# A decoder layer on eight cores: the adaLN modulation product in row form, computed during the first FFN

## The chip, the cores and the metric

The kernel runs on all eight cores of one Trainium2 chip. Each core takes 1024 of the 8192 tokens, and the 128 tokens before them as a halo, through the whole layer; every core loads all weights. The time is the device time of the slowest core, in microseconds (us).

## The reference, cut to what matters

```python
def modulate(h, shift, scale):
    return h * (1 + scale) + shift

mod = (silu(c) @ w_ada + b_ada).reshape(B, 9, 1, D)       # c: (1, 2048), w_ada: (2048, 9*2048)

h = modulate(rms_norm(x, g_ffn1), mod[:, 0], mod[:, 1])
x = x + 0.5 * mod[:, 2] * swiglu(h, w_ffn1_gu, w_ffn1_down)          # D_FF = 5632

h = modulate(rms_norm(x, g_mix), mod[:, 3], mod[:, 4])
u_pool, q, k, v, ga, gb = split(h @ w_in)
y_pool = multiscale_pool(u_pool, pool_mix, pool_scale) @ w_pool_up
y_attn = swa_sink_attention(q, k, v, ...) @ w_attn_up
x = x + mod[:, 5] * ((sigmoid(ga) * y_pool + sigmoid(gb) * y_attn) @ w_o)

h = modulate(rms_norm(x, g_ffn2), mod[:, 6], mod[:, 7])
x = x + 0.5 * mod[:, 8] * swiglu(h, w_ffn2_gu, w_ffn2_down)
```

There is one conditioning vector c for all tokens, so `mod` is nine vectors of 2048 numbers: a product of one row with a matrix of 2048 by 18432.

## The kernel before

The residual x lies in SBUF as `xT` (fp32, channels on partitions, 16 chunks of 128 channels by 1152 tokens), its normed form as `hT` (bf16). The program goes through these stages: the products ada 0 and ada 1; a norm; FFN1; a norm; the mixer (projections q, k, v; attention; pooling; a merge stage); a norm; FFN2. Instructions stand on each engine in the order in which the Python code makes them: PE (TensorE), ACT (ScalarE), DVE (VectorE), POOL (GpSimd) and SP (SyncE) each run their own queue in order, and semaphores tie them together.

**Weights** come in slabs of one size (128 partitions of 4096 bf16 numbers) through `Ring`: six slots, of which two may be used in the FFN phases only. All slabs stand in one list, in the order in which they are used. A DMA for the next slab of the list is put in POOL's queue as soon as `done` or `retire` gives a slot back, and there it waits until the last matmul that read that slot is through. `tile_phase` says to which phase a slab belongs.

**ada.** `compute_mod(i, cbs)` makes vector i of `mod` in eight pieces `cb` of 256 columns, one slab each. A piece is 2 times 16 matmuls with the slab as the stationary side (128x128) and one column of silu(c), `sc`, as the moving side, into a column of PSUM bank 7. After the eighth piece DVE adds the bias (L341) and `finish_mod` derives what the norms and gates need. Where the pieces stand: ada 0 and 1 before the first norm; ada 2, 3 and 4 in `hook1` at the end of FFN1's iterations, four pieces after each of iterations 0 and 1, and one after each of 2 to 17; ada 5 in the second norm, between its reciprocals (L364) and its scaling (L379); ada 6 and 7 in attention, one piece per block; ada 8 in the third norm.

**norm**: ACT squares the 16 chunks (L368), PE sums them with a matrix of ones, ACT takes a root (L362), DVE the reciprocal (L364), an optional hook follows, then DVE scales each chunk (L379) and ACT adds the shift (L383).

**ffn**: 22 iterations of 256 columns of D_FF, and two more for what is left. An iteration `gi` holds the slabs g and u of its own columns and d, the down slab of `gi - 2`. Six units of 16 matmuls with g and 16 with u alternate with eight down units each (two matmuls a unit), ACT makes silu (L413), DVE the product (L415) and the update of `xT` (L432). All three slots are given back in the order g, u, d behind the last unit, then comes the hook.

**The merge stage** alternates `stage_gu(mp)`, which holds four slabs (ga, gb, pu, au), and `stage_down(mp - 1)`, which holds one, w_o. It has four slots. Its updates are shared by DVE (L811), ACT (L804) and POOL (L807).

Every matmul is recorded at one line, L326, and every slab's DMA at L271.

Of the kernel before, what the change touches and what calls it, by code (L numbers as in the profile page):

```python
# [120 lines left out]
def build_program(debug=False):  # L121
# [27 lines left out]
    def kview(w):  # L149
        return w.rearrange("(kc p) n -> p kc n", p=128)  # L150
# [7 lines left out]
    with contextlib.ExitStack() as es:  # L158
# [80 lines left out]
        class Ring:  # L239
# [12 lines left out]
            @staticmethod  # L252
            def tile_phase(tag):
                if tag[0] == "ada":
                    return "f1" if tag[1] <= 4 else "mix"
                return "f1" if tag[0] == "f1" else ("f2" if tag[0] == "f2" else "mix")
# [73 lines left out]
        def compute_mod(i, cbs=range(8)):  # L330
            for cb in cbs:
                sl, sr = W.pop(("ada", i, cb), [(v3(16, 256), kview(w_ada)[:, :, i * D + cb * 256: i * D + (cb + 1) * 256])])
                t = v3(16, 256)(sl)
                for mm in range(2):
                    ch = cb * 2 + mm
                    mm_group(banks[7][:, ch:ch + 1],
                             [(t[:, kc, mm * 128:(mm + 1) * 128], sc[:, kc:kc + 1]) for kc in range(16)],
                             [sr, R["sc"]], bres[7])
                W.retire()
                if cb == 7:  # L340
                    S.op("dve", lambda e, i=i: e.tensor_tensor(out=mod[:, i * 16:(i + 1) * 16], in0=banks[7][:, 0:16],  # L341
                                                                in1=bada[:, i * 16:(i + 1) * 16], op=ALU.add),
                         reads=[bres[7], R["par"]], writes=[R["mod"]])
                    finish_mod(i)
# [121 lines left out]
        def program():  # L466
# [13 lines left out]
            S.op("dve", lambda e: e.memset(epsb[:, 1:2], float(64 * EPS)), writes=[R["ones"]])  # L480
            S.op("act", lambda e: e.activation(out=sc, in_=c_v, func=AF.Silu), reads=[R["par"]], writes=[R["sc"]])
            for k in range(3):
# [5 lines left out]

            pend = [(i, cb) for i in (2, 3, 4) for cb in range(8)]

            def hook1(gi):
                n = 4 if gi < 2 else 1
                for _ in range(n):
                    if pend:
                        i, cb = pend.pop(0)
                        compute_mod(i, [cb])
# [6 lines left out]
            W.set_phase("mix")  # L503
            norm(1, 3, 0, TT, TB1, mid_hook=lambda: compute_mod(5))
            if debug:
# [17 lines left out]
        def mixer():  # L523
# [142 lines left out]
            for kvh in range(2):  # L666
# [272 lines left out]
```

How the kernel before makes its waits and increments, by code:

```python
                def body(e):  # L832
                    for item in S.prog[en]:
                        if item[0] == "w":
                            e.wait_ge(sems[item[1]], item[2])
                        else:
                            ins = item[1](e)
                            ins.then_inc(sems[item[2]], item[3])
```

## Time and profile before

| | us |
|---|---|
| median of the two timed runs | 3445.12 |
| the two runs | 3347.48 and 3542.76 |
| the profiled execution | 3350.47 |
| its span, slowest core (core 2) | 3348.9 |

| engine | busy, us | share of the span |
|---|---|---|
| PE (matmuls) | 2791.7 | 83% |
| DVE | 1746.9 | 52% |
| ACT | 432.2 | 13% |
| POOL | 417.3 | 12% |

The table's shares are means over stages that differ: FFN1 and FFN2 together last some 2070 us of the span, the three norms with what stands in them some 220 us. A row of a timeline is a run of instructions of one line on one engine; in square brackets stands how long the engine was idle before it, and what ended that.

### The profile page before, as it was taken

Reading aid. Unit: us, or ns where it says so; the run is one execution under the profiler, and the core shown is the slowest. Engines: PE = TensorE matmul, PEld = TensorE weight load, DVE = VectorE, ACT = ScalarE, POOL = GpSimd, SP = SyncE. Lnnn points to the kernel's source line nnn. Section 1 sums busy time; section 2 is a strip of 40 time slices with the busy share of each in tenths; the row PEclk is TensorE's granted clock in tenths of the full one; section 3 lists DMA queues with packets and bytes.
Section 4 is the critical chain, followed back from the end, with each engine's and each line's share of the span. In section 5 each row is a group of like instructions: output and inputs, shape, how many; then the busy total and the mean of one; then the engine's idle time right before and its main releaser. Section 6 shows DMA issues by size and latency. Waiting matters only on the chain.

```text
span 3348.9 us, 45454 instructions; the slowest of 8 cores (3293.0 to 3348.9 us)
## 1 busy us (share of the span) xinstructions
PE 2791.7 (83%) x16166; PEld 1406.7 (42%) x16166; DVE 1746.9 (52%) x2503; ACT 432.2 (13%) x638; POOL 417.3 (12%) x382
## 2 busy tenths in 40 slices
PE   0157999999999997296668888895399999999997
PEld 0134556556666562143233333332144444444442
DVE  0031666666666668387641333334236666666667
ACT  2030000000000002233221111113200000000000
POOL 1100000000000000103300233223100000000000
PEclk9978999999999999596689999997699999999999
DMA  9959668657866543959743463335955555555532
GB/s 196 140 64 132 77 86 101 86 79 89 101 82 82 78 64 42 110 63 130 89 59 44 57 87 55 55 51 75 126 72 78 78 78 78 78 78 78 78 64 101
DMA packets 427511, 281.45 MB, mean 84 GB/s; under 512 B 15136, under 2 KB 409504, under 8 KB 427040
## 3 DMA queue, kind: packets, MB, share of 16 engines
q0 software_dynamic: 421968, 257.97, 59.7%
q1 hardware_dynamic: 5328, 20.60, 1.8%
q8 instruction: 138, 2.26, 0.3%
q14 instruction: 77, 0.63, 0.1%
HBM read 528.10 MB, written 8.39 MB: 160 GB/s over the span
## 4 chain that ended last, share of the span: by engine, by line
PE 71%; DMA 13%; DVE 8%; issue 3%; ACT 2%; POOL 2%; another core or an unknown queue 1%; DVEq 0%; POOLq 0%; ACTq 0%; SPq 0%
PE ps L326 71%; DMA arena<-w_ada 6%; DMA arena<-w_ffn_down 2%; DVE arena L432 2%; DMA arena<-w_o 2%; POOL arena L807 2%; DVE arena L659 1%; DVE arena L364 1%; DMA arena<-w_attn_up 1%; DVE arena L379 1%; ACT arena L383 1%; DVE arena L811 1%; DMA arena<-w_ffn_gu 1%; DVE arena L718 1%
## 5 line engine op out<-in xcount | busy, mean ns | idle before, releaser
L326 PE MATMUL ps<-arena 128*128 128x512 bf16 (+4 forms) x16166 | 2791.7, 331 | 549.5 <-DMA arena<-w_ada 212.5
L326 PEld LDWEIGHTS ps<-arena 128*128 128x128 bf16 (+1 forms) x16166 | 1406.7, 99 | 1934.0 <-issue 792.9
L432 DVE SCALAR_TENSOR_TENSOR arena<-ps,arena 128x384 f32<-128x384 f32 (+1 forms) x1760 | 1125.4, 667 | 109.7 <-PE ps L326 8.0
L415 DVE TENSOR_TENSOR arena<-arena,ps 128x384 bf16<-128x384 f32 (+1 forms) x220 | 133.8, 608 | 714.7 <-PE ps L326 714.7
L413 ACT ACTIVATE arena<-ps 128x384 f32<-128x384 f32 (+1 forms) x220 | 117.3, 533 | 1809.1 <-PE ps L326 1062.0
L271 POOL DMA_DIRECT2D arena<-w_ffn_gu x88 | 100.9, 1149 | 951.4 <-PE ps L326 917.0
L811 DVE SCALAR_TENSOR_TENSOR arena<-ps,arena 128x512 f32<-128x512 f32 x171 | 121.2, 747 | 86.7 <-PE ps L326 44.8
L271 POOL DMA_DIRECT2D arena<-w_ffn_down x44 | 30.7, 698 | 837.6 <-PE ps L326 837.6
L271 POOL DMA_DIRECT2D arena<-w_ada x72 | 83.7, 1166 | 378.5 <-PE ps L326 377.2
L364 DVE RECIPROCAL arena<-arena 128x512 f32<-128x512 f32 (+1 forms) x30 | 90.8, 3025 | 64.2 <-ACT arena L362 64.2
L341 DVE TENSOR_TENSOR arena<-ps,arena 128x16 f32<-128x16 f32 x9 | 1.5, 171 | 234.9 <-PE ps L326 234.9
L807 POOL TENSOR_TENSOR arena<-arena 128x512 f32<-128x512 f32 x85 | 106.3, 1267 | 96.7 <-DVE arena L811 66.3
L781 DVE TENSOR_TENSOR arena<-arena,ps 128x512 f32<-128x512 f32 x32 | 22.0, 688 | 153.5 <-PE ps L326 153.5
L779 DVE TENSOR_TENSOR arena<-arena,ps 128x512 f32<-128x512 f32 x32 | 22.0, 688 | 126.5 <-PE ps L326 114.1
L804 ACT ACTIVATE arena<-ps,arena 128x512 f32<-128x512 f32 x85 | 58.4, 687 | 143.5 <-PE ps L326 76.5
L383 ACT ACTIVATE arena<-arena 128x1152 bf16<-128x1152 f32 (+1 forms) x48 | 58.5, 1219 | 98.6 <-DVE arena L379 96.5
L379 DVE SCALAR_TENSOR_TENSOR arena<-arena 128x1152 f32<-128x1152 f32 (+1 forms) x48 | 63.9, 1371 | 4.4 <-ACT arena L383 4.1
L368 ACT ACTIVATE arena<-arena 128x1152 bf16<-128x1152 f32 (+1 forms) x48 | 50.8, 1117 | 98.5 <-DVE arena L432 53.4
L271 POOL DMA_DIRECT2D arena<-w_in x29 | 33.4, 1155 | 224.1 <-PE ps L326 224.1
L659 DVE RECIPROCAL arena<-arena 128x512 f32<-128x512 f32 x16 | 53.6, 3353 | 1.6
L642 POOL TENSOR_TENSOR arena<-arena 128x512 bf16<-128x512 f32 x32 | 40.7, 1271 | 58.9 <-ACT arena L634 47.5
L634 ACT ACTIVATE arena<-ps 128x512 f32<-128x512 f32 x64 | 35.4, 595 | 65.5 <-DVE arena L642 45.6
(45 smaller groups left out, 267.9 us busy)
## 6 DMA issues: line engine op xcount, KB each, us to landing
arena<-w_ffn_gu POOLq DMA_DIRECT2D x88, 1024.0 KB, 16.0
arena<-w_ada POOLq DMA_DIRECT2D x72, 1024.0 KB, 19.7
arena<-w_ffn_down POOLq DMA_DIRECT2D x44, 1024.0 KB, 12.2
arena<-w_in POOLq DMA_DIRECT2D x24, 1024.0 KB, 12.4
arena<-xT SPq DMA_DIRECT2D x16, 576.0 KB, 19.6
arena<-w_o POOLq DMA_DIRECT2D x8, 1024.0 KB, 9.5
yT<-arena SPq DMA_DIRECT2D x16, 512.0 KB, 2.6
arena<-w_pool_up POOLq DMA_DIRECT2D x8, 512.0 KB, 15.8
```

The costliest lines, as they stand in the source:

```text
L271: S.dma("pool", (lambda e, dst=dst, src=src: e.dma_start(out=dst, in_=src)), f"slot{sl}", reads=(), writes=[sres[sl]] if k == 0 else [])
L326: ins = e.matmul(out_ap, l, r, start=(i == 0), stop=(i == n - 1), **kw)
L364: S.op("dve", lambda e: e.reciprocal(out=out_ap, in_=out_ap), reads=writes, writes=writes)
L379: S.op("dve", lambda e, c=c, tb_=tb_: e.scalar_tensor_tensor(out=tb_[:, t0:t1], in0=xT[:, c, t0:t1], scalar=a_v[k][:, c:c + 1], in1=tmpC[: ...
L383: S.op("act", lambda e, c=c, tb_=tb_: e.activation(out=hT[:, c, t0:t1], in_=tb_[:, t0:t1], func=AF.Identity, bias=mod[:, shift_i * 16 + c: ...
L413: S.op("act", lambda e: e.activation(out=sg[q][:, 0:n], in_=pg[:, 0:n], func=AF.Silu), reads=[rg], writes=[sgres[q]])
L415: S.op("dve", lambda e: e.tensor_tensor(out=act[sl_][jj][:, b0:b1], in0=sg[q][:, 0:n], in1=pu[:, 0:n], op=ALU.mult), reads=[ru, sgres[q]], ...
L432: S.op("dve", lambda e: e.scalar_tensor_tensor(out=xT[:, m, b0:b1], in0=po[:, 0:n], scalar=gate_v[gate_k][:, m:m + 1], in1=xT[:, m, b0:b1] ...
L659: S.op("dve", lambda e: e.reciprocal(out=rec_t, in_=den_t), reads=[den_r], writes=[rec_r])
L804: S.op("act", lambda e, po=po, m=m, qq=qq: e.activation(out=xo_t[qq], in_=po[:, :], func=AF.Copy, scale=gate_v[1][:, m:m + 1]), reads=[ro, ...
L807: S.op("pool", lambda e, m=m, b0=b0, b1=b1, qq=qq: e.tensor_tensor(out=xT[:, m, b0:b1], in0=xT[:, m, b0:b1], in1=xo_t[qq], op=ALU.add), re ...
L811: S.op("dve", lambda e, po=po, m=m, b0=b0, b1=b1: e.scalar_tensor_tensor(out=xT[:, m, b0:b1], in0=po[:, :], scalar=gate_v[1][:, m:m + 1], ...
```

## The change

A piece of ada is turned round. The vector silu(c) becomes the stationary side, each of its 16 parts repeated over 32 columns (`screp`), and the slab streams past it, 256 columns at a time. The 16 matmuls of a piece go to four column tiles of the array, and four sums of four lie on four groups of 32 partitions of one PSUM bank. ACT copies the bank to SBUF (`rowbuf`, fp32), and two fp32 matmuls with a column of ones add up the 128 partitions and turn each half of the row into a column of bank 7. Each sum is held 32 times, so DVE multiplies by 1/32 when it adds the bias.

All of ada 2 to 8 now stands in FFN1: four pieces after each of iterations 0 and 1, then the rest spread evenly, by `-(-len(pend) // (NG + 2 - gi))`: three after each of iterations 2 to 5, two after each of 6 to 23. The two norms and attention have none. In the merge stage pu and au share one slab, with two DMAs.

```diff
             @staticmethod
             def tile_phase(tag):
                 if tag[0] == "ada":
-                    return "f1" if tag[1] <= 4 else "mix"
+                    return "f1"
...
                 t = v3(16, 256)(sl)
+                pm_, rm_ = ps_next()
+
+                def fn(e, t=t, pm_=pm_):
+                    ins = None
+                    for a in range(4):
+                        for j in range(4):
+                            kc = 4 * a + j
+                            ins = e.matmul(pm_[32 * j:32 * j + 32, 0:256], screp[:, kc, :], t[:, kc, :],
+                                           start=(a == 0), stop=(a == 3), tile_position=(0, 32 * j))
+                    return ins
+                S.op("pe", fn, reads=[sr, R["sc"]], writes=[rm_])
+                W.retire()
+                qq = modq[0] % 2
+                modq[0] += 1
+                S.op("act", lambda e, pm_=pm_, qq=qq: e.activation(out=rowbuf[qq], in_=pm_[:, 0:256], func=AF.Copy),
+                     reads=[rm_], writes=[rowres[qq]])
                 for mm in range(2):
                     ch = cb * 2 + mm
-                    mm_group(banks[7][:, ch:ch + 1],
-                             [(t[:, kc, mm * 128:(mm + 1) * 128], sc[:, kc:kc + 1]) for kc in range(16)],
-                             [sr, R["sc"]], bres[7])
-                W.retire()
+                    mm_group(banks[7][:, ch:ch + 1], [(rowbuf[qq][:, mm * 128:(mm + 1) * 128], onesf[:, 0:1])],
+                             [rowres[qq], R["ones"]], bres[7])
...
-            pend = [(i, cb) for i in (2, 3, 4) for cb in range(8)]
+            pend = [(i, cb) for i in (2, 3, 4, 5, 6, 7, 8) for cb in range(8)]
 
             def hook1(gi):
-                n = 4 if gi < 2 else 1
+                n = 4 if gi < 2 else -(-len(pend) // (NG + 2 - gi))
...
-            norm(1, 3, 0, TT, TB1, mid_hook=lambda: compute_mod(5))
+            norm(1, 3, 0, TT, TB1)
...
-            norm(2, 6, HALO, TT, TB2, mid_hook=lambda: compute_mod(8))
+            norm(2, 6, HALO, TT, TB2)
...
                     partA(kvh, n, buf)
-                    compute_mod(6 + kvh, [n])
...
-                for nm, wv, col0, kk in (("ga", kview(w_in), 2304, 16), ("gb", kview(w_in), 4352, 16),
-                                         ("pu", kview(wpu), 0, 8), ("au", kview(wau), 0, 8)):
-                    s_, r_ = W.pop((nm, mp), [(v3(kk, 256), wv[:, :, col0 + mp * 256: col0 + (mp + 1) * 256])])
...
+                s_, rpu = W.pop(("pau", mp), [((lambda s: s[:, 0:2048].rearrange("p (a b) -> p a b", a=8)), kview(wpu)[:, :, mp * 256:(mp + 1) * 256]),
+                                              ((lambda s: s[:, 2048:4096].rearrange("p (a b) -> p a b", a=8)), kview(wau)[:, :, mp * 256:(mp + 1) * 256])])
```

What it moves on the engines, at three places. First PE's queue in FFN1, from the end of iteration 2 to the start of iteration 4. `128x384` are the matmuls of the FFN, 288 in an iteration; `128x1` and `32x256` belong to ada. Before:

```order
L326 MATMUL ps<-arena 128x384 x288
L326 MATMUL ps<-arena 128x1 x32
L326 MATMUL ps<-arena 128x384 x288
L326 MATMUL ps<-arena 128x1 x32
L326 MATMUL ps<-arena 128x384 x288
```

and in the change (L347 is the new row form, L332 the line that was L326):

```order
L332 MATMUL ps<-arena 128x384 x288
L347 MATMUL ps<-arena 32x256 x16
L332 MATMUL ps<-arena 128x1 x2
L347 MATMUL ps<-arena 32x256 x16
L332 MATMUL ps<-arena 128x1 x2
L347 MATMUL ps<-arena 32x256 x16
L332 MATMUL ps<-arena 128x1 x2
L332 MATMUL ps<-arena 128x384 x288
```

One piece of 32 matmuls became three pieces, each of 16 and, behind a copy on ACT, 2.

Second POOL's queue at the same place, where the slabs' DMAs are issued. Before:

```order
L271 DMA arena<-w_ffn_gu 128x16x256 x2
L271 DMA arena<-w_ffn_down 128x2x2048
L271 DMA arena<-w_ada 128x16x256
L271 DMA arena<-w_ffn_gu 128x16x256 x2
L271 DMA arena<-w_ffn_down 128x2x2048
```

and in the change (L277 is the line that was L271):

```order
L277 DMA arena<-w_ffn_gu 128x16x256 x2
L277 DMA arena<-w_ffn_down 128x2x2048
L277 DMA arena<-w_ada 128x16x256 x3
L277 DMA arena<-w_ffn_gu 128x16x256 x2
L277 DMA arena<-w_ffn_down 128x2x2048
```

Between one iteration's down slab and the next iteration's g and u there are now three slabs of ada (two from iteration 6 on), in the same six slots.

Third ACT's queue from FFN1 into the second norm. Before: silu, then the norm's squares, roots and shifts, then the mixer's first table:

```order
L413 ACTIVATE arena<-ps 128x384 x132
L368 ACTIVATE arena<-arena 128x1152 x16
L362 ACTIVATE arena<-ps,arena 128x384 x3
L383 ACTIVATE arena<-arena 128x1152 x16
L551 ACTIVATE arena<-arena 128x1024
```

and in the change (L434 silu, L354 the new copies, L389 the squares, L383 the roots, L404 the shifts):

```order
L434 ACTIVATE arena<-ps 128x384 x6
L354 ACTIVATE arena<-ps 128x256 x6
L389 ACTIVATE arena<-arena 128x1152 x16
L383 ACTIVATE arena<-ps,arena 128x384 x3
L404 ACTIVATE arena<-arena 128x1152 x16
```

The copies of the pieces of iterations 21, 22 and 23 stand ahead of the squares. The start of the program looks alike: 16 copies, of ada 0 and 1, stand ahead of the first norm's 16 squares, where before there was nothing.

## Rows read from the trace of the kernel before

**Rows 1.** Busy us per stage (FFN1, norm, merge, norm): window, length, PE, PEld, DVE...
```profile
208.60:1340.40 1131.80, 1076.59 (x7104) 634.72 (x7104) 687.17 (x1193) 84.63 (x149) 91.23 (x88) 0.98 0.64 82
1340.40:1423.00 82.60, 18.69 (x304) 12.58 (x305) 29.98 (x21) 23.11 (x20) 9.14 (x8) 0.56 0.91 109
...
1763.00:2315.00 552.00, 478.03 (x2048) 198.30 (x2047) 186.98 (x267) 97.89 (x150) 144.29 (x126) 0.96 0.45 62
2315.00:2408.00 93.00, 19.09 (x288) 11.14 (x289) 27.29 (x21) 36.27 (x35) 12.07 (x11) 0.56 0.89 105
```

**Rows 2.** PE's waits, whole run: who, for what, us in total, times, longest.
```profile
PE ps L326 <- DMA arena<-w_ada: 212.5, 24, 38.9
...
PE ps L326 <- DMA arena<-w_o: 24.1, 7, 4.3
...
PE ps L326 <- DMA arena<-w_attn_up: 9.3, 6, 2.8
```

**Rows 3.** PE's timeline at the second seam of FFN1 (start, length, what, idle before).
```profile
305.75 4.33 PE L326 MATMUL ps<-arena 128*128 128x384 bf16 x16 [7.58 <-DMA arena<-w_ffn_gu]
314.43 5.10 PE L326 MATMUL ps<-arena 128*128 128x384 bf16 x16 [4.35 <-DMA arena<-w_ffn_gu]
321.00 24.21 PE L326 MATMUL ps<-arena 128*128 128x384 bf16 x148 [1.48 <-DMA arena<-w_ffn_down]
```

**Rows 4.** DMA issues of that seam, one by one: KB, us to landing.
```profile
arena<-w_ffn_gu POOLq DMA_DIRECT2D x1, 1024.0 KB, 12.6
arena<-w_ffn_gu POOLq DMA_DIRECT2D x1, 1024.0 KB, 18.5
arena<-w_ffn_down POOLq DMA_DIRECT2D x1, 1024.0 KB, 23.9
```

**Rows 5.** DMA issues of one seam of FFN2 (at 2500 us), likewise.
```profile
arena<-w_ffn_gu POOLq DMA_DIRECT2D x1, 1024.0 KB, 8.9
arena<-w_ffn_gu POOLq DMA_DIRECT2D x1, 1024.0 KB, 11.1
arena<-w_ffn_down POOLq DMA_DIRECT2D x1, 1024.0 KB, 13.3
```

**Rows 6.** PE's groups by shape, 420 to 1300 us: count, busy us, mean ns, idle.
```profile
L326 PE MATMUL ps<-arena 128*128 128x384 bf16 x5225 | 859.8, 326 | 11.8 <-DVE arena L432 6.4 <-DMA arena<-w_ffn_down 3.6 <-DVE arena L415 0.7
L326 PE MATMUL ps<-arena 128*128 128x1 bf16 x448 | 13.2, 163 | 0.0
```

**Rows 7.** ACT's groups by shape, whole run, same columns.
```profile
L413 ACT ACTIVATE arena<-ps 128x384 f32<-128x384 f32 x132 | 64.7, 490 | 988.5 <-PE ps L326 973.6 <-DVE arena L432 14.9
...
L368 ACT ACTIVATE arena<-arena 128x1152 bf16<-128x1152 f32 x32 | 35.6, 1155 | 94.2 <-DVE arena L432 53.4 <-DMA arena<-xT 40.8
...
L619 ACT ACTIVATE arena<-ps 128x128 bf16<-128x128 f32 x1 | 0.3, 277 | 0.3 <-PE ps L326 0.3
```

**Rows 8.** Timeline of the second norm, all engines; the last row is DVE's.
```profile
1340.48 4.09 PE L326 MATMUL ps<-arena 128*128 128x384 bf16 x16 [5.42 <-ACT arena L368]
...
1345.94 0.58 ACT L362 ACTIVATE arena<-ps,arena 128x384 f32<-128x384 f32 x1
...
1346.67 4.40 PE L326 MATMUL ps<-arena 128*128 128x384 bf16 x16 [2.10 <-ACT arena L362]
...
1397.18 0.17 DVE L341 TENSOR_TENSOR arena<-ps,arena 128x16 f32<-128x16 f32 x1 [39.08 <-PE ps L326]
```

**Rows 9.** Waits in the third norm, 2290 to 2450 us.
```profile
DVE arena L341 <- PE ps L326: 35.7, 1, 35.7
```

**Rows 10.** PE's timeline in the merge stage, start of one w_o part.
```profile
1930.48 7.79 PE L326 MATMUL ps<-arena 128*128 128x512 bf16 x28 [4.11 <-DMA arena<-w_o]
```

**Rows 11.** PE's timeline in attention, one iteration.
```profile
1547.37 4.92 PE L326 MATMUL ps<-arena 128*64 128x512 bf16 x44 [2.29 <-DVE arena L660]
```

More of the change, by code:

```diff
@@ L188, in build_program @@
         epsb = alloc_f32(2)
+        screp = alloc_bf(16 * 32).rearrange("p (k j) -> p k j", k=16)
+        scf = alloc_f32(16)
+        onesf = alloc_f32(32)
+        rowbuf = [alloc_f32(256), alloc_f32(256)]
+        rowres = [Res(), Res()]
+        modq = [0]
         tmpA = alloc_f32(TT)
@@ L333, in compute_mod @@
                 t = v3(16, 256)(sl)
+                pm_, rm_ = ps_next()
[13 more added lines that the diff above has]
+                     reads=[rm_], writes=[rowres[qq]])
                 for mm in range(2):
                     ch = cb * 2 + mm
-                    mm_group(banks[7][:, ch:ch + 1],
-                             [(t[:, kc, mm * 128:(mm + 1) * 128], sc[:, kc:kc + 1]) for kc in range(16)],
-                             [sr, R["sc"]], bres[7])
-                W.retire()
+                    mm_group(banks[7][:, ch:ch + 1], [(rowbuf[qq][:, mm * 128:(mm + 1) * 128], onesf[:, 0:1])],
+                             [rowres[qq], R["ones"]], bres[7])
                 if cb == 7:
-                    S.op("dve", lambda e, i=i: e.tensor_tensor(out=mod[:, i * 16:(i + 1) * 16], in0=banks[7][:, 0:16],
-                                                                in1=bada[:, i * 16:(i + 1) * 16], op=ALU.add),
+                    S.op("dve", lambda e, i=i: e.scalar_tensor_tensor(out=mod[:, i * 16:(i + 1) * 16], in0=banks[7][:, 0:16],
+                                                                       scalar=1.0 / 32.0, in1=bada[:, i * 16:(i + 1) * 16],
+                                                                       op0=ALU.mult, op1=ALU.add),
                          reads=[bres[7], R["par"]], writes=[R["mod"]])
@@ L480, in program @@
             S.op("dve", lambda e: e.memset(epsb[:, 1:2], float(64 * EPS)), writes=[R["ones"]])
-            S.op("act", lambda e: e.activation(out=sc, in_=c_v, func=AF.Silu), reads=[R["par"]], writes=[R["sc"]])
+            S.op("dve", lambda e: e.memset(onesf, 1.0), writes=[R["ones"]])
+            S.op("act", lambda e: e.activation(out=scf, in_=c_v, func=AF.Silu), reads=[R["par"]], writes=[R["sc"]])
+            for kc in range(16):
+                S.op("dve", lambda e, kc=kc: e.tensor_scalar(out=screp[:, kc, :], in0=onesf[:, 0:32], scalar1=scf[:, kc:kc + 1],
+                                                             scalar2=None, op0=ALU.mult), reads=[R["sc"], R["ones"]], writes=[R["sc"]])
             for k in range(3):
@@ L758, in stage_gu @@
             def stage_gu(mp):
-                ts = []
-                for nm, wv, col0, kk in (("ga", kview(w_in), 2304, 16), ("gb", kview(w_in), 4352, 16),
-                                         ("pu", kview(wpu), 0, 8), ("au", kview(wau), 0, 8)):
-                    s_, r_ = W.pop((nm, mp), [(v3(kk, 256), wv[:, :, col0 + mp * 256: col0 + (mp + 1) * 256])])
-                    ts.append((v3(kk, 256)(s_), r_))
-                (tga, rga), (tgb, rgb), (tpu, rpu), (tau, rau) = ts
+                s_, rga = W.pop(("ga", mp), [(v3(16, 256), kview(w_in)[:, :, 2304 + mp * 256: 2304 + (mp + 1) * 256])])
+                tga = v3(16, 256)(s_)
+                s_, rgb = W.pop(("gb", mp), [(v3(16, 256), kview(w_in)[:, :, 4352 + mp * 256: 4352 + (mp + 1) * 256])])
+                tgb = v3(16, 256)(s_)
+                s_, rpu = W.pop(("pau", mp), [((lambda s: s[:, 0:2048].rearrange("p (a b) -> p a b", a=8)), kview(wpu)[:, :, mp * 256:(mp + 1) * 256]),
+                                              ((lambda s: s[:, 2048:4096].rearrange("p (a b) -> p a b", a=8)), kview(wau)[:, :, mp * 256:(mp + 1) * 256])])
+                tpu = s_[:, 0:2048].rearrange("p (a b) -> p a b", a=8)
+                tau = s_[:, 2048:4096].rearrange("p (a b) -> p a b", a=8)
+                rau = rpu
                 sl_ = mp % 2
```

## The prediction

> **What bounds the kernel now.** I read the busy time by stage first, then the waits of TensorE (PE), then single stages as timelines. In FFN1 PE is busy for 1076.59 of 1131.80 us [rows 1]: PE bounds that stage, and what is added to its queue there is paid for. In the two norms PE is busy 18.69 of 82.60 us and 19.09 of 93.00 us [rows 1]: a chain of ScalarE (ACT) squares, PE sums, VectorE (DVE) scaling sets their length, and PE has room. In the merge stage PE is busy 478.03 of 552.00 us [rows 1].
>
> The longest wait of PE is for w_ada, 212.5 us [rows 2]. It is not all to be won: most of it lies before FFN1, where the first 16 slabs are loaded in both kernels. The part that can go stands on DVE's side: in the mixer's norm DVE is held 39.08 us at L341, behind the eight pieces of ada 5 [rows 8], and in the last norm 35.7 us behind ada 8 [rows 9]. In the merge stage PE waits for w_o 24.1 us and for w_attn_up 9.3 us [rows 2], the former 4.11 us in one period [rows 10].
>
> The two timed runs lie 195 us apart (3347.48 and 3542.76); their median 3445.12 is only their midpoint. The profiled execution took 3350.47 us (span 3348.9), beside the lower run, so the sum starts at 3350.5.
>
> **The change, part by part.** *The norms lose ada.* With no pieces in the hook, DVE goes from its reciprocals straight to the scaling: −39 and −36 us.
>
> *The squares come later.* ACT did nothing for ada before; now each piece has a copy on ACT, and the order shows the copies of ada 0 and 1 ahead of the first norm's 16 squares, and those of FFN1's last hooks ahead of the second norm's. Before, the squares of the second norm ran along with FFN1's last units, and PE waited just 5.42 us for them [rows 8]. Now the 16 squares, 1155 ns each [rows 7], begin when the last piece is done: 18.5 us, less the one that was exposed anyway: +17 us. The first norm likewise: its squares used to run while slabs arrived; they now follow the last slab: +17 us. In the last norm no copies stand ahead: 0.
>
> *The merge stage.* w_pool_up and w_attn_up share a slot, so three slots are open rather than four, and the fourth holds w_o ahead of its use. Both waits should go: 33.4 us by [rows 2]; I take −32, as POOL now issues one more DMA at each seam. What follows the first matmuls there is evacuation by DVE, ACT and POOL, which starts earlier by as much.
>
> *Attention.* The pieces of ada 6 and 7 stood between waits of PE for DVE (2.29 us before one iteration's matmuls [rows 11]); there DVE sets the pace. Taking them out: 0.
>
> So far: 17 + 17 − 39 − 36 − 32 = −73 us.
>
> *FFN1, what a piece costs.* Before: 13.2 us for 448 one-column matmuls [rows 6], 14 pieces, so 0.94 us. After: 16 matmuls of 256 columns. A 384-column one takes 859.8/5225 = 0.165 us [rows 6], so 256 columns take 0.11 us: 1.76 us if they run one after another, 0.44 if four column tiles run at once. Then PE waits for an ACT copy of 256 columns; 128 take 277 ns and 384 take 490 [rows 7], so about 0.385, and a hand-over of 0.15 us each way (ACT's row ends at 1346.52, PE starts at 1346.67 [rows 8]): 0.68. Then two fp32 matmuls, which no row shows: between two one-column rows (0.06) and the whole old piece (0.94). Sum 1.2 to 3.4 us; I take the middle, 2.2, as no row is nearer to one end. It is dearer than what it replaces.
>
> The Trainium skill (TensorEngine Tiling (Array Packing), "When to Use Tiling") recommends just this swap when the streamed side has few columns, with up to four tiles at once; by it the matmuls would take the 0.44. But the rows show the one-column form cheap already, and the rule prices neither the copy between the matmuls nor the fp32 sum.
>
> *FFN1, when the next slabs land.* This is the largest term. Of six slots an iteration holds three (g, u, d). With one piece per iteration the other three hold ada, next g, next u, and only d is issued late. With two pieces they hold ada, ada, next g; next u takes g's slot and next d takes u's. With three (iterations 2 to 5) even next g is late. A slot is free after its last reader, and the last unit is 16 matmuls for g, 16 for u, 16 for down, 2.63 us each. With T the end of the iteration, the issues fall at T − 5.27, T − 2.63 and T. From issue to landing rows show, for a first, second and third slab of such a burst, 12.6, 18.5 and 23.9 us in FFN1 [rows 4], and 8.9, 11.1 and 13.3 us in FFN2 [rows 5]. So the second lands at T + 8.5 to T + 15.9, middle 12.2; the third at T + 13.3 to T + 23.9, middle 18.6. I take the middles: the bursts are longer than FFN2's and spread as theirs.
>
> In a boundary with two pieces d, the second slab, is needed after the pieces and one g and one u group (5.27 us). If it lands at T + 12.2, the iteration is longer by 12.2 − 5.27 = 6.9 us whatever the pieces take (up to 3.4 each). After such waits matmuls start slowly: 16 of them took 4.33 and 5.10 us instead of 2.63 [rows 3], which is near the lower of the clock's two levels; most of it falls into the wait for d, and I add 0.5. Less the old boundary (0.94 and about 0.3 of wait): 6.2 us, for 15 boundaries (6 to 20) 93 us. With three pieces: 18.6 − 5.27 = 13.3, plus 2 for the clock, less 1.2: 14.1, times 4 = 56. Iterations 0 and 1 have four pieces in both kernels and wait 7.58, 4.35 and 1.48 us already at the second seam [rows 3]: dearer pieces fill those waits, +3. The last six pieces lie partly under DVE's backlog, +8. Sum 160 us.
>
> The Trainium skill (TensorE: Matmul & The Clock Gate, "HAM oscillation — how this bites in real kernels") warns of this shape: bursts of matmuls between DMA waits start at half clock each time. The rows agree; by it each seam would pay as in [rows 3], which is in the dear rival below.
>
> **Total:** 3350.5 − 73 + 160 = 3437.5, rounded to 3440 us.
>
> **Rivals.**
> (1) *Loads land as in FFN2.* Second slab at T + 8.5: the two pieces (4.4 us) cover it, 4.4 − 1.2 = 3.2 × 15 = 48; third at T + 13.3: 8.0 + 1 − 1.2 = 7.8 × 4 = 31; with 11: 90. Time 3368, no difference that counts. For it: FFN2's rows [rows 5], where cores no longer load in step. Against: FFN1's bursts [rows 4] are longer, and now five or six slabs each.
> (2) *The other side, not slower.* One thing decides: FFN1's added cost. Below 73 us the change does not lose. That needs the cheap piece (1.2 us) and FFN2's landings: (3.2 − 1.2) × 15 + (8.0 − 1.2) × 4 + 4 = 61, time 3338. Against it speaks that four-way tiling, cheap fp32 and quick loads must all hold.
> (3) *Dear seams.* Landings as in [rows 4] at every seam and a slow restart: (15.9 − 5.27 + 2 − 1.2) × 15 + (23.9 − 5.27 + 2 − 1.2) × 4 + 11 = 171 + 78 + 11 = 260, time 3537. For it: these are the rows of FFN1 itself. Against: a core that is held back drifts out of step with its neighbours, and its loads then meet less traffic.
>
> **How the numbers follow.** Forecast 0.55, alone between 3395 and 3490; rival 1 0.20; rival 2 0.10; rival 3 0.15. The range 3365 to 3525 holds the forecast, rival 1 and nearly half of rival 3, and leaves out rival 2. Two per cent, about what a measurement of this kernel can tell, is 67 us, so slower begins at 3417. Of the forecast 0.45 lies above it, and all of rival 3, 0.15: slower 0.60. Faster needs below 3284, an FFN1 that costs nothing more, against every row: 0.03. The rest, 0.37, is within.
>
> **What would show it.** In the changed kernel's profile: L341's wait gone in both later norms; ACT's squares in one block after the last copy; PE's waits for w_o gone; FFN1 some 160 us longer, with PE waiting for w_ffn_gu and w_ffn_down at nearly each seam rather than for ACT. The forecast is wrong if those waits are short (then pieces alone count, rival 1 or 2), if a piece takes well over 3.4 us of PE, so that it and not the landing sets the seam, or if the first two norms don't grow by 17 us each.

## The result, and the profile after

| | before | after |
|---|---|---|
| median, us | 3351.92 (10 runs) | 3398.37 (11 runs) |
| profiled execution, us | 3350.47 | 3400.91 |
| its span, slowest core, us | 3348.9 (core 2) | 3399.3 (core 5) |

The changed kernel takes 1.0141 times as long, 95% interval 1.0115 to 1.0168: slower by 1.4%, or some 47 us. Some executions of either kernel were disturbed and are several per cent longer; ratios leave them out, and where a median below is far above its lowest run, the ratio or the profiled execution is the one to read.

From the page of the changed kernel, its span and the busy time of PE and ACT:

```profile
span 3399.3 us, 43970 instructions; the slowest of 8 cores (3350.7 to 3399.3 us)
PE 2840.0 (84%) x15302; PEld 1423.2 (42%) x15302; DVE 1750.3 (51%) x2520; ACT 457.9 (13%) x710; POOL 417.1 (12%) x382
```

The busy time by stage on its slowest core (window, length, then busy time and count of PE, PEld, DVE, ACT, POOL, granted clock, DMA share, GB/s). In order: FFN1, the second norm, the merge stage, the third norm, as in [rows 1]:

```profile
225.60:1496.50 1270.90, 1154.77 (x7456) 675.67 (x7456) 688.99 (x1198) 88.34 (x191) 127.88 (x120) 0.95 0.73 99
1496.50:1556.10 59.60, 12.20 (x48) 5.62 (x48) 29.99 (x21) 39.14 (x36) 0.00 (x0) 0.59 0.12 16
1893.00:2404.00 511.00, 463.17 (x2048) 194.64 (x2048) 186.66 (x267) 97.91 (x151) 144.13 (x125) 0.98 0.48 66
2404.00:2457.50 53.50, 8.52 (x32) 3.29 (x32) 26.56 (x18) 36.28 (x35) 2.39 (x3) 0.60 0.44 59
```

Against [rows 1], FFN1 grew from 1131.80 to 1270.90 us, the norms fell from 82.60 to 59.60 and from 93.00 to 53.50, and the merge stage fell from 552.00 to 511.00. FFN1's DMA share rose from 0.64 to 0.73, and that of the second norm fell from 0.91 to 0.12: the slabs of ada are now loaded where PE is at work. With stages cut alike in both traces (from the last shift of one norm to the last update of the FFN, and so on), slowest core against slowest core:

| stage, us | before | after | difference | forecast |
|---|---|---|---|---|
| start to FFN1, first norm in it | 208.5 | 225.6 | +17.1 | +17 |
| FFN1 | 1130.6 | 1270.9 | +140.3 | +160 |
| second norm | 83.6 | 59.6 | −24.0 | −22 |
| mixer | 892.9 | 847.9 | −45.0 | −32 |
| third norm | 92.3 | 53.5 | −38.8 | −36 |
| FFN2 | 941.0 | 941.9 | +0.9 | 0 |
| sum | 3348.9 | 3399.3 | +50.4 | +87 |

Who PE waited for (whole run: waits in total, times, longest), the lines that answer to [rows 2] and the new ones:

```profile
PE ps L347 <- DMA arena<-w_ada: 123.4, 16, 36.8
PE ps L332 <- ACT arena L389: 52.8, 3, 20.5
PE ps L332 <- ACT arena L354: 48.2, 72, 0.9
PE ps L332 <- DMA arena<-w_ffn_gu: 37.8, 12, 6.1
PE ps L332 <- DMA arena<-w_ffn_down: 28.1, 13, 4.9
PE ps L332 <- DMA arena<-w_attn_up: 6.6, 1, 6.6
```

The wait for w_ada fell by 89 us, in 16 waits instead of 24: ada 0 and 1 alone are left. w_o, 24.1 us in [rows 2], has no line any more, and w_attn_up has one wait instead of six. New are L354, ACT's copy in each of the 72 pieces (48.2/72 = 0.67 us each), and the longer waits for the squares, L389 (52.8 us, where L368 had 25.9 before).

Now FFN1 in three stretches, each from the last silu of one iteration to that of another; a seam is the boundary between one iteration and the next. The stretches are iterations 0 and 1, then 2 to 5 (three pieces at a seam after the change), then 6 to 20 (two pieces). Same columns as above; first the kernel before (core 2):

```profile
239.90:357.80 117.90, 90.02 (x722) 54.22 (x721) 29.95 (x54) 5.91 (x13) 13.30 (x12) 0.86 0.94 108
357.80:550.90 193.10, 190.81 (x1282) 115.61 (x1281) 124.70 (x217) 11.75 (x24) 16.59 (x16) 1.00 0.70 88
550.90:1267.80 716.90, 713.19 (x4706) 431.38 (x4705) 467.91 (x814) 44.12 (x90) 56.74 (x56) 1.00 0.63 83
```

and the kernel after (core 5):

```profile
257.10:377.60 120.50, 95.20 (x626) 55.75 (x625) 30.03 (x54) 8.97 (x21) 13.29 (x12) 0.84 0.91 105
377.60:640.30 262.70, 222.01 (x1394) 129.06 (x1393) 125.03 (x218) 16.38 (x37) 25.71 (x24) 0.90 0.77 97
640.30:1423.30 783.00, 748.15 (x4922) 448.56 (x4921) 469.19 (x818) 55.62 (x121) 79.01 (x75) 0.99 0.70 102
```

The differences are +2.6, +69.6 and +66.1 us: four seams with three pieces cost as much as fifteen with two. In the last stretch PE is busy 35.0 us longer and idle 31.1 us longer (34.9 against 3.7).

One of the two-piece seams, PE's timeline (start, length, operation, in brackets the idle time before and what ended it):

```profile
645.20 0.62 PE L347 MATMUL ps<-arena 128*32 128x256 bf16 x16
646.46 0.58 PE L332 MATMUL ps<-arena 128*128 128x1 f32 x4 [0.64 <-ACT arena L354]
646.96 0.62 PE L347 MATMUL ps<-arena 128*32 128x256 bf16 x16
648.22 3.20 PE L332 MATMUL ps<-arena 128*128 128x1 f32 x20 [0.64 <-ACT arena L354]
651.58 2.76 PE L332 MATMUL ps<-arena 128*128 128x384 bf16 x16 [0.16 <-issue]
656.47 5.74 PE L332 MATMUL ps<-arena 128*128 128x384 bf16 x24 [2.13 <-DMA arena<-w_ffn_down]
```

A piece is 16 matmuls (0.62 us), a wait of 0.64 us for ACT's copy and the fp32 pair; from one start to the next, 645.20 to 646.96, it takes 1.76 us. g is there, u is there, and d is 2.13 us late (it was issued at 643.21 us and took 13.0 us).

The DMA issues of the two-piece stretch, then of the three-piece stretch (count, KB each, median us from issue to landing):

```profile
arena<-w_ffn_gu POOLq DMA_DIRECT2D x29, 1024.0 KB, 10.7
arena<-w_ffn_down POOLq DMA_DIRECT2D x16, 1024.0 KB, 12.0
...
arena<-w_ffn_gu POOLq DMA_DIRECT2D x9, 1024.0 KB, 15.9
arena<-w_ffn_down POOLq DMA_DIRECT2D x4, 1024.0 KB, 22.6
```

In the two-piece seams d lands 12.0 us after its own issue, on this core; on the other seven the medians lie between 11.6 and 11.9. With three pieces, where d is the third slab of the burst, it takes 22.6.

### The profile page after: what moved, and what is told of

Its sections match the earlier page's. It is cut to its first block, busy times and chain, and to the rows that moved or that the text cites. A ratio compares the mean times of both kernels' runs of the same rounds, so it can differ in the third digit from the quotient of the medians.

```text
span 3399.3 us, 43970 instructions; the slowest of 8 cores (3350.7 to 3399.3 us)
## 1 busy us (share of the span) xinstructions
PE 2840.0 (84%) x15302; PEld 1423.2 (42%) x15302; DVE 1750.3 (51%) x2520; ACT 457.9 (13%) x710; POOL 417.1 (12%) x382
## 4 chain that ended last, share of the span: by engine, by line
PE 72%; DMA 11%; DVE 8%; ACT 3%; issue 3%; POOL 2%; another core or an unknown queue 1%; DVEq 0%; ACTq 0%; POOLq 0%
PE ps L332 71%; DMA arena<-w_ffn_down 6%; DMA arena<-w_ada 4%; DVE arena L453 2%; POOL arena L834 2%; DVE arena L684 2%; DVE arena L385 1%; ACT arena L389 1%; DVE arena L400 1%; ACT arena L404 1%; DVE arena L838 1%; DMA arena<-w_ffn_gu 1%; DVE arena L742 1%; PE ps L347 1%
## 5 line engine op out<-in xcount | busy, mean ns | idle before, releaser
L332 PE MATMUL ps<-arena 128*128 128x384 bf16 (+4 forms) x14150 | 2791.0, 359 | 427.9 <-ACT arena L404 84.2
L332 PEld LDWEIGHTS ps<-arena 128*128 128x128 bf16 (+2 forms) x14150 | 1395.6, 103 | 1833.5 <-issue 695.6
L436 DVE TENSOR_TENSOR arena<-arena,ps 128x384 bf16<-128x384 f32 (+1 forms) x220 | 133.7, 608 | 821.6 <-PE ps L332 821.6
L434 ACT ACTIVATE arena<-ps 128x384 f32<-128x384 f32 (+1 forms) x220 | 117.3, 533 | 1782.4 <-PE ps L332 1024.3
L277 POOL DMA_DIRECT2D arena<-w_ffn_gu x88 | 101.0, 1148 | 1724.8 <-PE ps L332 1706.0
L347 PE MATMUL ps<-arena 128*32 128x256 bf16 x1152 | 52.7, 311 | 123.8 <-DMA arena<-w_ada 123.4
L838 DVE SCALAR_TENSOR_TENSOR arena<-ps,arena 128x512 f32<-128x512 f32 x171 | 120.9, 746 | 59.0 <-PE ps L332 32.9
L277 POOL DMA_DIRECT2D arena<-w_ada x72 | 83.0, 1155 | 212.1 <-PE ps L347 143.2
L277 POOL DMA_DIRECT2D arena<-w_in x29 | 33.4, 1154 | 524.6 <-PE ps L332 524.4
L347 PEld LDWEIGHTS ps<-arena 128*32 128x32 bf16 x1152 | 27.6, 104 | 134.4 <-issue 132.4
L354 ACT ACTIVATE arena<-ps 128x256 f32<-128x256 f32 x72 | 27.6, 384 | 369.8 <-PE ps L347 369.8
L404 ACT ACTIVATE arena<-arena 128x1152 bf16<-128x1152 f32 (+1 forms) x48 | 58.6, 1220 | 22.7 <-DVE arena L400 21.2
L277 POOL DMA_DIRECT2D arena<-w_ffn_down x44 | 30.7, 697 | 186.5 <-PE ps L332 186.5
## 6 DMA issues: line engine op xcount, KB each, us to landing
arena<-w_ffn_gu POOLq DMA_DIRECT2D x88, 1024.0 KB, 11.2
arena<-xT SPq DMA_DIRECT2D x16, 576.0 KB, 19.5
```

The costliest lines, as they stand in the source:

```text
L277: S.dma("pool", (lambda e, dst=dst, src=src: e.dma_start(out=dst, in_=src)), f"slot{sl}", reads=(), writes=[sres[sl]] if k == 0 else [])
L332: ins = e.matmul(out_ap, l, r, start=(i == 0), stop=(i == n - 1), **kw)
L347: ins = e.matmul(pm_[32 * j:32 * j + 32, 0:256], screp[:, kc, :], t[:, kc, :], start=(a == 0), stop=(a == 3), tile_position=(0, 32 * j))
L404: S.op("act", lambda e, c=c, tb_=tb_: e.activation(out=hT[:, c, t0:t1], in_=tb_[:, t0:t1], func=AF.Identity, bias=mod[:, shift_i * 16 + c: ...
L434: S.op("act", lambda e: e.activation(out=sg[q][:, 0:n], in_=pg[:, 0:n], func=AF.Silu), reads=[rg], writes=[sgres[q]])
L436: S.op("dve", lambda e: e.tensor_tensor(out=act[sl_][jj][:, b0:b1], in0=sg[q][:, 0:n], in1=pu[:, 0:n], op=ALU.mult), reads=[ru, sgres[q]], ...
```

## The experiments

All are edits of the changed kernel, but for one that is an edit of the kernel before.

**The old piece in the new place.** The row form is replaced by the one-column form; when the pieces stand, and which slabs they hold, stays as in the changed kernel.

```diff
...
-                S.op("pe", fn, reads=[sr, R["sc"]], writes=[rm_])
-                W.retire()
...
-                S.op("act", lambda e, pm_=pm_, qq=qq: e.activation(out=rowbuf[qq], in_=pm_[:, 0:256], func=AF.Copy),
-                     reads=[rm_], writes=[rowres[qq]])
                 for mm in range(2):
                     ch = cb * 2 + mm
-                    mm_group(banks[7][:, ch:ch + 1], [(rowbuf[qq][:, mm * 128:(mm + 1) * 128], onesf[:, 0:1])],
-                             [rowres[qq], R["ones"]], bres[7])
+                    mm_group(banks[7][:, ch:ch + 1],
+                             [(t[:, kc, mm * 128:(mm + 1) * 128], sc[:, kc:kc + 1]) for kc in range(16)],
+                             [sr, R["sc"]], bres[7])
+                W.retire()
...
```

> The changed kernel with the old column form of a piece (32 one-column matmuls, 0.94 us, no copy on ACT, no fp32 sum) and the new places of all pieces, all else as changed. It computes the same. Theory A (the row form's price is the squares that its copies hold up, and little of it the pieces): both first norms give back 17 us each, 34 us in all; the two-piece iterations of FFN1, 51.4 to 52.4 us in the changed kernel, fall only to about 51, since the down slab then lands at T + 9.4 (issued at T - 2.6, 12.0 us to landing) and is needed at T + 7.2; FFN1 -5 to -15 us, total about 3398 - 34 - 10 = 3354. Theory B (the pieces' own length sets the two-piece seams): they fall by 2 x (1.76 - 0.94) = 1.6 us or more to 50 or below, FFN1 -30 us, total about 3334.

Measured: ratio to the kernel before 1.0079 (1.0024 to 1.0134); span 3386.1 us on core 6. Its stages: 207.3 us to FFN1, FFN1 1291.6, second norm 44.8. Without copies on ACT the squares are early again, which gives −18 and −15 us against the changed kernel, but FFN1 is no shorter, though a piece costs PE half. On core 6 it is 21 us longer than on the changed kernel's core 5, half of that in iterations 0 and 1, where the granted clock was 0.73 against 0.84; the other seven cores took 1244.7 to 1274.2 us, and the eight cores of the changed kernel 1226.8 to 1272.2. The time, some 3378 us by the ratio, missed theory A's 3354 as well as theory B's 3334: FFN1 gave nothing back.

**The longer piece.** The 16 matmuls of a piece are done three times. As `start` is set at each `a == 0`, every round begins its sums anew, the last one stays, and `mod` is the same:

```diff
-                    for a in range(4):
+                    for a in (0, 1, 2, 3) * 3:
```

> The changed kernel with each piece's 16 matmuls done three times over (the first two rounds' sums are thrown away), so a piece takes about 0.9 to 1.0 us more of PE; the result is the same. If the pieces set the two-piece seams (B), these 15 iterations grow by 1.9 us each, to about 53.6, and FFN1 by 28 us or more. If the landing of the slabs sets them as the forecast had it (A: d at T + 12.2, pieces free up to 3.4 us each), they stay at 51.7. Both say that the four three-piece iterations (58 to 68 us) hardly move, since slabs set those.

Measured: 3405.92 us, ratio 1.0180 (1.0143 to 1.0217), span 3395.5 us against 3399.3 of the changed kernel; FFN1 1269.5 us against 1270.9. The stretch of iterations 6 to 20, first with the old piece (core 6), then with the long one (core 2):

```profile
641.70:1426.90 785.20, 739.19 (x5282) 447.09 (x5281) 469.15 (x818) 44.16 (x90) 79.10 (x75) 0.99 0.70 101
...
633.10:1416.10 783.00, 762.79 (x5882) 471.29 (x5881) 468.56 (x818) 55.63 (x121) 78.92 (x75) 1.00 0.70 102
```

PE's waits in that same stretch (total, times, longest): the changed kernel,

```profile
PE ps L332 <- ACT arena L354: 19.5, 30, 0.9
PE ps L332 <- DMA arena<-w_ffn_down: 13.5, 8, 2.1
```

the old piece,

```profile
PE ps L332 <- DMA arena<-w_ffn_down: 34.8, 15, 3.0
PE ps L332 <- DMA arena<-w_ffn_gu: 11.2, 15, 1.5
```

and the long piece:

```profile
PE ps L332 <- ACT arena L354: 19.5, 30, 0.9
PE ps L332 <- DMA arena<-w_ffn_down: 0.6, 1, 0.6
```

These three are the key to FFN1. The stretch is 785.2, 783.0 and 783.0 us long, while the busy time of PE goes from 739.19 over 748.15 to 762.79. With the short piece PE waits for the landing at all 15 seams, 46.0 us in all; with the piece of the change at 8 of 15, 13.5 us; with the long piece at none but one. What a piece takes away from PE, the wait gives back. This holds beyond the slowest core: over the eight cores the stretch lasts 784.3 to 792.7 us with the old piece, 777.8 to 787.6 with that of the change and 782.3 to 793.0 with the long one.

Part of what gives way is not a wait. At five of the other seven seams of the changed kernel no load is late, but matmuls behind the pieces run slowly: from 755.70 to 759.80 us, behind two pieces, the granted clock was 0.58, so mostly the lower of its two levels, 1.2 GHz. (At the remaining two PE waits some 0.8 us for DVE's product, L436.) The FFN's matmuls in the stretch, in the changed kernel and with the long piece:

```profile
L332 PE MATMUL ps<-arena 128*128 128x384 bf16 x4322 | 716.7, 329 | 15.4 <-DMA arena<-w_ffn_down 13.5 <-DVE arena L436 1.7 <-issue 0.2
...
L332 PE MATMUL ps<-arena 128*128 128x384 bf16 x4322 | 705.3, 326 | 0.7 <-DMA arena<-w_ffn_down 0.6
```

They are busy 11.4 us longer in the changed kernel, 0.76 us a seam. So the landing, with slow matmuls beside it, sets these seams as long as a piece is short, and two long pieces just fill the same time.

**Six, then two.** The surplus pieces of iterations 2 to 5 go to iterations 0 and 1, where PE waits for loads anyhow:

```diff
-                n = 4 if gi < 2 else -(-len(pend) // (NG + 2 - gi))
+                n = 6 if gi < 2 else 2
```

> The changed kernel with six pieces after iterations 0 and 1 and two after every other, so no seam of FFN1 issues g late. Theory: the four iterations 2 to 5 fall from 58 to 68 us to about 52, -45 to -60 us together, and iterations 0 and 1 grow by 5 to 10 us each, for the two slabs that now stand ahead of g: FFN1 -30 to -50 us, total 3350 to 3368. Rival (the three-piece seams are dear because all cores still load in step early in FFN1, not because g is late): iterations 2 to 5 stay near 58 to 60, total 3385 or more.

Measured: ratio 1.0118 (1.0072 to 1.0164), span 3383.8 us. The three stretches of FFN1 (core 0), as above:

```profile
255.40:410.60 155.20, 103.84 (x705) 61.76 (x704) 29.92 (x54) 10.44 (x24) 17.84 (x16) 0.77 0.93 109
410.60:630.10 219.50, 203.51 (x1315) 120.41 (x1313) 124.90 (x218) 14.83 (x32) 21.19 (x20) 0.97 0.69 97
630.10:1408.30 778.20, 747.71 (x4922) 448.17 (x4921) 469.08 (x818) 55.62 (x120) 79.03 (x75) 0.99 0.70 102
```

Iterations 2 to 5 fell by 43 us, to 219.5/4 = 54.9 each, near the 51.9 (778.2/15) of the later two-piece ones; so it is the third slab that makes these seams dear, more than their place early in FFN1. But iterations 0 and 1 grew by 35 us, where 10 to 20 were expected: the DMA share there was 0.91 with four pieces and is 0.93 with six, so there was little room for four more slabs. The time therefore stays at 3385 us in the profiled execution, near the changed kernel's and where the rival had put it, though the rival's reason does not hold.

**The shared slab alone.** In the kernel before, only `stage_gu` is exchanged for that of the change:

```diff
...
-                                         ("pu", kview(wpu), 0, 8), ("au", kview(wau), 0, 8)):
...
+                s_, rpu = W.pop(("pau", mp), [((lambda s: s[:, 0:2048].rearrange("p (a b) -> p a b", a=8)), kview(wpu)[:, :, mp * 256:(mp + 1) * 256]),
+                                              ((lambda s: s[:, 2048:4096].rearrange("p (a b) -> p a b", a=8)), kview(wau)[:, :, mp * 256:(mp + 1) * 256])])
```

> The kernel before with one part of the change alone: w_pool_up and w_attn_up share a slab, so w_o has a slot ahead of its use. If the whole of the mixer's gain (45 us from the slowest core's profile to the slowest core's) comes from this, the mixer falls by about 42 and the time to 3310; if the waits of PE for w_o and w_attn_up are all (33 us in total by the profile of before), by 32, time 3320, and the rest belongs to the pieces that left attention.

Measured: ratio 0.9883 (0.9838 to 0.9927), so 1.2% or 39 us faster than the kernel before; the mixer takes 853.8 us against 892.9. PE's waits in its merge stage:

```profile
PE ps L326 <- DVE arena L814: 32.6, 35, 2.1
PE ps L326 <- DMA arena<-w_attn_up: 5.9, 1, 5.9
```

All waits for w_o are gone. This one edit, without anything else, is a gain, and 39 of the 45 us of the mixer. The 6 us that are left may belong to the pieces taken out of attention; that is a subtraction, and no run takes them out alone.

**Squares ahead of the copies.** The first norm's squares are written before ada 0, and the hook of iteration 22 takes all of the last four pieces, so that no copy is left in the last hook, ahead of the second norm's squares:

```diff
...
+            squares(0, TT)
             compute_mod(0)
...
-                n = 4 if gi < 2 else -(-len(pend) // (NG + 2 - gi))
+                n = 4 if gi < 2 else (4 if gi == 22 else -(-len(pend) // (NG + 2 - gi)))
```

> The changed kernel with the squares taken out from behind the copies: those of the first norm are issued ahead of ada 0 and 1, and iteration 22 takes the last four pieces, so that no copy stands behind iteration 23 and the second norm's squares can run along with its updates. It computes the same. Theory of the forecast: each of the two norms was lengthened by 17 us by that; start to FFN1 falls from 224 to 207 us, the second norm from 59 to about 43, time 3398 - 33 = 3365. Rival: the block of squares only stands where another wait would stand (PE's sums wait for something else), and less than 10 us come back.

Measured: 3364.44 us, ratio 1.0051 (1.0033 to 1.0069); span 3362.2 us. The start to FFN1 takes 205.4 us instead of 225.6 and the second norm 45.0 instead of 59.6. The row that answers to [rows 8], in the changed kernel (ACT, then PE):

```profile
1495.59 16.94 ACT L389 ACTIVATE arena<-arena 128x1152 bf16<-128x1152 f32 x16
...
1512.78 5.07 PE L332 MATMUL ps<-arena 128*128 128x384 bf16 x16 [16.36 <-ACT arena L389]
```

and with the squares ahead:

```profile
1476.31 4.68 PE L332 MATMUL ps<-arena 128*128 128x384 bf16 x16 [5.42 <-ACT arena L389]
```

After the last copy all 16 squares run in one block, 16.94 us, and PE waits 16.36 us; moved ahead, the wait is the 5.42 us of [rows 8] again. The late squares cost 35 us in the two norms together.

**Pieces inside the iteration.** A piece stands behind the second unit of an iteration, another behind the third, and so on, instead of all behind the iteration, and each gives its own slot back at once, so that ada never holds up the next g, u and d at the seam:

```diff
...
-                W.retire()
+                W.done(ha)
...
-                for u_ in gus:
+                for ui, u_ in enumerate(gus):
                     u_()
...
+                    hook(gi, ui)
...
-                hook(gi)
```

with `hook1(gi, ui)` doing one piece from unit 1 on (the units count from 0): four in each of iterations 0 and 1, the rest spread over iterations 2 to 21. It ran in three versions: in the row form,

> The changed kernel with the pieces of FFN1 moved into the iteration, one behind each of its units 1, 2, 3 and so on, instead of behind its end, and each piece giving back only its own slot; iterations 2 to 9 take three pieces, 10 to 21 two. It computes the same. The slots of ada then come free 20 us and more before the next g, u and d are needed. If FFN1's cost is the late issue of those slabs, PE's waits for w_ffn_gu and w_ffn_down go (some 60 us in FFN1) and an iteration costs 46.8 us plus 1.8 us for each piece, 52.2 or 50.4: FFN1 from 1248 to about 1175 us (median core), time 3325. If DMA is short of bandwidth with five or six slabs in an iteration (rival), the waits stay, FFN1 is above 1225, time above 3375.

in the row form with the squares of the first norm ahead of ada 0,

> The row form with both mendings: pieces inside the iterations and done by iteration 21, squares of the first norm ahead of the copies. It computes the same. Start to FFN1 207 us, FFN1 1175, second norm 44, the rest as in the changed kernel: 207 + 1175 + 44 + 847 + 54 + 942 = 3269 us. Against e7 it prices the row form itself: 56 pieces at 0.8 us more each, 45 us. If the row form is free where its copy and sum lie beside other work, it comes out at e7's 3222.

and with the old one-column piece inside the iteration, the rest as in the changed kernel:

> The same move of the pieces into the iteration, with the old column form of a piece and so without copies ahead of the squares; w_pool_up and w_attn_up share a slab. It computes the same. An iteration should cost 46.8 us plus 0.94 for each piece: FFN1 about 1128 us, against 1122 before with 24 pieces and 1268 with the column form at the end of iterations; the two norms without ada 45 and 54 us, the mixer 847: 206 + 1128 + 45 + 847 + 54 + 942 = 3222 us, 4% below the kernel before. Rival: bandwidth, as above, FFN1 above 1180 and the time above 3275.

Measured: the first has a profiled execution of 3298.9 us and no ratio; FFN1 takes 1185.8 us in it. The second: 3284.37 us, ratio 0.9817 (0.9784 to 0.9850), FFN1 1180.3. The third: 3237.47 us, ratio 0.9678 (0.9653 to 0.9703), FFN1 1132.2 against 1130.6 before. The first came out 26 us below what was expected (3325), the other two 15 us above (3269 and 3222). Iterations 6 to 20, of the second (core 3) and of the third (core 2):

```profile
564.30:1325.50 761.20, 739.91 (x4982) 445.70 (x4981) 468.18 (x820) 56.87 (x123) 81.20 (x77) 1.00 0.85 107
...
540.50:1269.00 728.50, 728.50 (x5378) 448.10 (x5377) 468.68 (x821) 44.13 (x90) 81.19 (x77) 1.00 0.92 112
```

In the third PE has no idle time at all in the stretch, at full clock. In the second 21.3 of 761.2 us are left, and all of it is one row:

```profile
PE ps L332 <- ACT arena L355: 21.3, 33, 0.7
```

which is ACT's copy, 0.65 us in each of 33 pieces. So the landing waits are gone once a piece's slot comes back within the iteration, and the rival, a lack of bandwidth, does not hold: the same slabs come in with the DMA share at 0.85 and 0.92. What remains is the form itself: 1180.3 − 1132.2 = 48 us in 56 pieces, 0.86 each, near 1.76 less the 0.94 of the old form (0.82). The third version is faster than both kernels; against before, its span loses 38.6 us in the second norm, 41.7 in the mixer and 35.2 in the third norm, and FFN1 pays 1.6.

## Why the prediction was right and wrong

The time, 3398.37 us, lies in the range and at the lower end of the forecast's own range (3395 to 3490). But the forecast put the time at +2.7% and 0.60 on slower by more than 2%, and it is +1.4%. Every step went in the forecast direction; four terms were mis-sized. Two of these errors, +14 us at the three-piece seams and −13 us in the mixer, cancel by luck.

| step, us | forecast | measured |
|---|---|---|
| first norm, squares later | +17 | +17.1 |
| second norm: ada 5 gone −39, squares later +17 | −22 | −24.0 |
| merge stage −32, attention 0 | −32 | −45.0 |
| third norm: ada 8 gone | −36 | −38.8 |
| iterations 0 and 1 | +3 | +2.6 |
| iterations 2 to 5, four seams | +56 | +69.6 |
| iterations 6 to 20, fifteen seams | +93 | +66.1 |
| last six pieces | +8 | +2.0 (what is left of FFN1) |
| FFN2 | 0 | +0.9 |
| sum | +87 | +50.5 |

**Norms.** Shown by the runs: no wait at the bias add any more, squares in one block after the copies, and both come back when the squares are moved ahead of the copies (−20.2 and −14.6 us).

**Two-piece seams: the step that failed.** The mechanism holds: d, issued when u's slot is free, sets the seam, the long and the short piece leave its length where it is, and with the slots given back inside the iteration the wait is gone. The sign named for it came out by half: PE waited for d at 8 of the 15 seams, 13.5 us, and longer for ACT's copies, 19.5 us. The size does not hold. I took T + 12.2 as the landing of a second slab, the middle between [rows 4] and [rows 5]. Measured it is 12.0 us after its own issue, and the issue stands at T − 2.63 by the sum, or T + 9.4. (In the seam shown POOL issues it at 643.21, and the last unit of PE ends, so T, at 645.2: T − 2.0, or T + 10.0 with the median landing; the hand-overs that the sum left out are that half microsecond. This seam's own landing, 13.0 us, is T + 11.0.) 9.4 − 5.27 + 0.5 − 1.2 = 3.4, and with 0.6 of hand-over 4.0; with slow matmuls of 0.76 us a seam, where I took 0.5, it is 4.3. Measured are 66.1/15 = 4.4, where the forecast had 6.2. That is 27 of the 37 us by which the sum was too high.

The trace of before did not settle it. [rows 4] is one early seam on the slowest core, where all slabs were late. Here are ada's slabs, the second of each burst, in the later FFN1 of the kernel before (count, KB, median us to landing), on core 2 and on core 5:

```profile
arena<-w_ada POOLq DMA_DIRECT2D x11, 1024.0 KB, 18.6
...
arena<-w_ada POOLq DMA_DIRECT2D x10, 1024.0 KB, 11.4
```

Over the eight cores these medians are 11.2 to 12.9 us on four and 15.3 to 18.6 on the other four. The lower group shows the 11.6 to 12.0 us that every core then had in the changed kernel, but the slowest core, whose time counts, spoke for 18.6. Rival 1, which took T + 8.5, was nearer at these seams than the forecast: the measured landing lies at T + 9.4 to T + 10.0. Its reason, that cores no longer load in step, no run shows.

**Three-piece seams.** Here it came out nearer the upper end: 69.6/4 = 17.4 us a seam, where the forecast had 14.1 and rival 3 had 19.4. At the first one PE waited as follows:

```profile
393.91 4.73 PE L332 MATMUL ps<-arena 128*128 128x384 bf16 x16 [5.87 <-DMA arena<-w_ffn_gu]
400.37 2.76 PE L332 MATMUL ps<-arena 128*128 128x384 bf16 x16 [1.74 <-DMA arena<-w_ffn_gu]
407.21 3.10 PE L332 MATMUL ps<-arena 128*128 128x384 bf16 x12 [4.08 <-DMA arena<-w_ffn_down]
```

and the three slabs landed as in [rows 4], in order g, u, d:

```profile
arena<-w_ffn_gu POOLq DMA_DIRECT2D x1, 1024.0 KB, 15.7
...
arena<-w_ffn_gu POOLq DMA_DIRECT2D x1, 1024.0 KB, 19.4
...
arena<-w_ffn_down POOLq DMA_DIRECT2D x1, 1024.0 KB, 23.8
```

d took 23.8 us here, 22.6 in the median of the four seams, where I had put the third slab at T + 18.6 out of 13.3 to 23.9: close to rival 3's rows, on this core. The granted clock was 0.90 in this stretch, where it had been 1.00; the 16 matmuls behind the wait of 5.87 us took 4.73 us, those behind 1.74 us took 2.76. The two-piece seams lose less by slow matmuls, 0.76 us each, and at some of them PE had not waited for a load. That a core whose matmuls come in bursts between load waits starts each at half clock is what the Trainium skill says (TensorE: Matmul & The Clock Gate, "HAM oscillation — how this bites in real kernels"). The rows behind the wait of 5.87 us agree.

**The piece.** I took 2.2 us out of 1.2 to 3.4; it takes 1.76. The matmuls do run in four column tiles at once: sixteen in 0.62 us, where one after another would have been 1.76, and in the long piece 48 in 1.49 us, 0.44 for each further sixteen. In the changed kernel the size of the piece did not decide the two-piece seams, as the forecast said. Where no landing stands in front, it does: 48 us for FFN1. Against the one-column form the row form loses 0.82 us a piece, by the copy and the fp32 pair behind the matmuls. The Trainium skill (TensorEngine Tiling (Array Packing), "When to Use Tiling") recommends a swap with column tiling for a narrow streamed side. The four tiles at once are borne out here, the gain is not.

**Merge stage.** I counted PE's waits for w_o and w_attn_up. In the merge stage's waits before, all loads together had 40.7 us (24.1 for w_o, 9.3 for w_attn_up, 5.8 for w_in, 1.5 for w_pool_up), of which 6.6 are left; I left out the last two, and PE's busy time fell too, from 478.03 to 463.17 us, at a granted clock of 0.98 instead of 0.96. The waits for DVE's evacuation (L811, now L838) went from 25.6 to 32.2 us: −34.1 − 14.9 + 6.6 = −42 of the window's −41. The matmuls behind the waits had been slow (28 of them took 7.79 us in [rows 10], 0.28 us each, where the stage's mean is 0.23), and I had priced only the waits. The shared slab alone gave 39 us.

**Tail.** The last pieces lie beside DVE's backlog almost wholly, 2.0 us.

## What to carry to other kernels

Work that is moved into a stage with a ring of weight slots can cost more through the slots it holds at the seam than through its own instructions (here giving the slots back inside the iteration took 85 us from FFN1's added 140): ask which load is issued late, and give a slot back inside the iteration rather than behind it. Read the landing of a load on every core and over all seams, not at one seam of the slowest core, and where the cores disagree, carry the spread into the range. When a cheap copy or activation is put on an idle engine, look what stands behind it in that engine's queue: here 16 squares, 35 us.

## What the runs showed of the hardware that was not expected

- In the two-piece seams slabs of 1 MB land 11.6 to 12.0 us after issue on all eight cores, although in the kernel before ada's slabs, also the second of their bursts, took 11.2 us on one core and 18.6 on another. Why the bursts of FFN1's first iterations are slow (15.7 to 23.8 us) was not settled: the traces of the cores have no common clock, so whether they load in step can't be seen. With two pieces the same iterations were near the later ones (54.9 us), so the number of slabs in a burst counts for most of it.
- Neighbouring cores (0 and 1, 2 and 3, 4 and 5, 6 and 7) are unequal: in the kernel before one of each two is 29 to 35 us longer than the other, in the changed kernel 25 to 31 us, and which one it is differs between the two. In the kernel before the four longer cores are those on which ada's slabs took 15.3 to 18.6 us; in the changed kernel the longer cores lose 15 to 20 us in the three-piece seams alone (262.7 against 243.3 us on cores 5 and 4). With the pieces inside the iteration the difference is 1 to 18 us. So some 30 us of either time go with the core of a pair whose slabs land later; why they do is not shown.
- One-column matmuls with a 128x128 stationary side are cheap: 1664 of them in 49.1 us of PE, 0.03 us each, in the third version above:

```profile
L332 PE MATMUL ps<-arena 128*128 128x1 bf16 x1664 | 49.1, 163 | 6.4 <-DMA arena<-w_ada 6.4
```

- Removing waits of 4 us also removed slow matmuls behind them: 14.9 us of PE's busy time in the merge stage, beside 34.1 us of waits.
